# Second projection of a two-block kernel: stores from ScalarE's queue, two places for the states' buffers, three operands kept for the second pass

## The chip, the cores and the metric

One core of a Trainium2 chip runs the whole kernel. Its engines are TensorE (PE, matrix products; its weight load is listed apart as PEld), VectorE (DVE), ScalarE (ACT), GpSimd (POOL) and SyncE (SP), which only starts transfers. Each engine works through its own list of instructions in order, and engines wait for one another by semaphores. The transfers run on 16 DMA engines. On-chip memory (SBUF) has 128 partitions; products gather in eight banks of PSUM. The metric is the device time of one execution, in microseconds; lower is better.

## The reference, cut to what matters

The kernel computes two blocks on a sequence of 2048 rows, 1024 wide, in float32. The change touches the second block only: its large projection, the two recurrences of states that it feeds, and how their results reach memory.

```python
def hybrid_mixer(h, w_in, b_in, conv_w, conv_b, rpb, ml_norm_w, w_out):
    proj = h @ w_in + b_in                 # 2048 x 1024 by 1024 x 4624
    (na_q, na_k, na_v, na_z, ml_q, ml_k, ml_v, ml_o, ml_z,
     i_f, f_f, i_b, f_b) = jnp.split(proj, split_idx, axis=-1)
    na_out = neighbourhood_attention(na_q, na_k, na_v, rpb) * jax.nn.silu(na_z)
    qk = jax.nn.silu(centred_short_conv(jnp.concatenate([ml_q, ml_k], axis=-1), conv_w, conv_b))
    mq, mk = jnp.split(qk, 2, axis=-1)
    # mv = ml_v; four heads of 128, four gates per head pair
    h_fwd = mlstm_chunkwise(mq, mk, mv, i_f, f_f)
    h_bwd = flip(mlstm_chunkwise(flip(mq), flip(mk), flip(mv), flip(i_b), flip(f_b)))
    ...                                     # norm, gates ml_o and ml_z
    return jnp.concatenate([na_out, ml_out], axis=-1) @ w_out

# inside mlstm_chunkwise, one step from chunk to chunk:
    C_new = decay[..., None, None] * C + jnp.einsum('bhs,bhse,bhsd->bhed', w, v_c, k_c)
```

## The kernel before, in words

The programs of the five engines are written by hand, one loop per engine, and they follow one another in these stages: the first block (to about 650 us), the **rows** (products whose results lie row by row: `mv`, `nv`, `mo`), the **columns** (the second projection proper, from about 900 to 1563 us), the attention, and the tail. There is no scheduler: the order on an engine is the order of the calls in its loop.

**Float32 products.** Each operand is kept as a high part (a copy rounded to fp32r) and a low part (the source less the high part). `mm3` (L145 to L147) makes three matmuls of them. A split is thus one copy on ScalarE and one subtraction on VectorE or POOL.

**The columns.** There are 24 groups, g = 0 to 23. A group makes 256 output columns for half of the sequence (1024 positions) by a scheme with seven products in place of eight, so it has seven steps, s = 0 to 6, of 12 matmuls of 128x512. Groups 0 to 11 work on the first half of the sequence, groups 12 to 23 on the second; the switch at group 12 (`TURN`) is called the turn. Operand `A[s]` of a step is made from the group's raw weights (`wra` and `wrb`, 1 MB each, used in turn): sums on POOL (L1601), high parts on ScalarE (L1614), low parts on POOL (L1631) for steps 0 to 3 and on VectorE (L1631, L1628) for steps 4 to 6. These run one group ahead of the products. Operand `B[s]` depends on the half of the sequence alone. At the turn all seven are made anew during group 11 and the start of group 12: the normed rows `hT` are read again (`r_load`, `r21_load`), summed (L1751 to L1764), and split by `t_split_high` (L1775, ScalarE) and `t_split_low` (L1785, VectorE for s = 1, 2, 3, 6, POOL for s = 0, 4, 5).

**Results.** VectorE and ScalarE combine the seven products into four outputs per group; these are stored as `nqh`, `nql`, `nkh`, `nkl`, `nz`, `mzc` (`store`, L1916 to L1923) or, after a convolution of five taps on VectorE (L1993), as `mk` and `mq` (`conv_store`, L2010). All of them are issued on SP.

**Ticks.** `ticks` (L2014 to L2023) places the steps of two smaller recurrences between the steps of the projection. The **gates** (18 ticks) begin in group 1, four to a group, ahead of steps 0, 2, 3 and 5. The **states** (33 ticks, 31 steps i = 0 to 30) begin in group 16, on the same four places. A states step loads 128 keys (`skC`, from `mk`) and values (`sv`, from `mv`), turns the keys on TensorE (L2813), weights the values on POOL (`swv`, L2782), multiplies both on TensorE (L2801), updates `state` on VectorE (L2763), and stores it (`CD`, SP, L2728). From step 16 on the turned keys come back from memory (`kTD`). `skC`, `sv`, `swv` and `state` have one place each. The loads of a step are issued at the step's own tick.

**SP's own order** in a group: result stores, the load of the weights two groups ahead (`w_load(g + 2)` at s = 0), the states' loads and store. In group 23 it also issues the first loads of the attention (`early_sp` at L2282: 16 of `hd`, then `vm`, `z`, `tab`) at the places s = 0 to 3, each ahead or behind a tick.

**Start of the rows.** While the first block finishes its tiles 12 to 15 (each needs the residual rows `xr`, L767), the rows' first operands `wset` are already loaded (`iraw`, L1174, two buffers used in turn) and split (ScalarE L1204, VectorE L1209); `early` (L1105) says which of these jobs go with which tile.

## Time and profile before

| | us |
|---|---|
| median of 3 runs (lowest, highest) | 2062.34 (2061.27, 2065.9) |
| profiled execution, its own time | 2061.46 |
| its span in the profile | 2059.7 |
| TensorE busy in that span | 1867.5 (91%) |
| VectorE, ScalarE, POOL busy | 1177.5, 726.7, 842.7 |

The span runs from the first to the last instruction that the profiler saw; the execution's own time is 1.8 us longer. The mean granted clock of TensorE was 0.962 of full speed. A bracket at the end of a timeline row, as `[8.15 <-DVE L L2582]`, says that the engine was idle for 8.15 us before this instruction and that VectorE's work on `L`, issued by line 2582, released it. A row of SP's queue (SPq) is the time in which a transfer was issued, not the time it took.

### The profile page before, as it was taken

Reading aid. Unit: us, or ns where it says so; the run is one execution under the profiler, and the core shown is the slowest. Engines: PE = TensorE matmul, PEld = TensorE weight load, DVE = VectorE, ACT = ScalarE, POOL = GpSimd, SP = SyncE. Lnnn points to the kernel's source line nnn. Section 1 sums busy time; section 2 is a strip of 40 time slices with the busy share of each in tenths; the row PEclk is TensorE's granted clock in tenths of the full one; section 3 lists DMA queues with packets and bytes.
Section 4 is the critical chain, followed back from the end, with each engine's and each line's share of the span. In section 5 each row is a group of like instructions: output and inputs, shape, how many; then the busy total and the mean of one; then the engine's idle time right before and its main releaser. Section 6 shows DMA issues by size and latency. Waiting matters only on the chain. (4 is left out here: it accounts for less than half of the span.)

```text
span 2059.7 us, 27098 instructions
## 1 busy us (share of the span) xinstructions
PE 1867.5 (91%) x9721; PEld 1521.9 (74%) x9721; DVE 1177.5 (57%) x2223; ACT 726.7 (35%) x1466; POOL 842.7 (41%) x1063
## 2 busy tenths in 40 slices
PE   6999999989998999999889969587885999799998
PEld 5888777768887877887678847466674667588886
DVE  6564556555665311136878488563543676677664
ACT  5421212223443200124434444232321666655552
POOL 3122323214631100235556666443551787644442
PEclk9999999999999999999999989798997999999999
DMA  5233324346885532233334523455557567856763
GB/s 168 85 96 99 90 70 126 100 148 233 309 258 176 177 93 66 79 118 115 104 102 155 194 65 104 139 177 179 189 174 235 176 202 222 294 171 231 249 224 108
DMA packets 255986, 324.55 MB, mean 158 GB/s; under 512 B 41446, under 2 KB 172422, under 8 KB 255820
## 3 DMA queue, kind: packets, MB, share of 16 engines
q1 hardware_dynamic: 238524, 270.38, 42.2%
q0 software_dynamic: 15024, 48.24, 6.4%
q10 hardware_dynamic: 2304, 4.20, 0.5%
q8 instruction: 78, 1.28, 0.3%
q14 instruction: 56, 0.46, 0.1%
HBM read 215.68 MB, written 107.54 MB: 157 GB/s over the span
## 5 line engine op out<-in xcount | busy, mean ns | idle before, releaser
L145 PE MATMUL banks<-iT,A 128*128 128x512 f32 x672 | 275.3, 410 | 30.1 <-POOL A L1631 20.5
L146 PE MATMUL banks<-iT,A 128*128 128x512 f32 x672 | 269.3, 401 | 0.0
L147 PE MATMUL banks<-iT,A 128*128 128x512 f32 x672 | 268.3, 399 | 0.0
L145 PE MATMUL banks<-hT,wu 128*128 128x512 f32 x512 | 202.0, 394 | 1.5 <-DVE hT L217 1.5
L147 PE MATMUL banks<-hT,wu 128*128 128x512 f32 x512 | 200.2, 391 | 0.0
L146 PE MATMUL banks<-hT,wu 128*128 128x512 f32 x512 | 200.0, 391 | 0.0
L145 PEld LDWEIGHTS banks<-iT,A 128*128 128x128 f32 x672 | 132.1, 197 | 60.9 <-issue 18.7
L145 PE MATMUL banks<-wset,iT 128*128 128x512 f32 (+1 forms) x416 | 157.2, 378 | 6.5 <-DVE wset L1209 6.5
L146 PE MATMUL banks<-wset,iT 128*128 128x512 f32 (+1 forms) x416 | 156.4, 376 | 0.0
L147 PE MATMUL banks<-wset,iT 128*128 128x512 f32 (+1 forms) x416 | 156.4, 376 | 0.0
L147 PEld LDWEIGHTS banks<-iT,A 128*128 128x128 f32 x672 | 130.7, 195 | 28.8
L146 PEld LDWEIGHTS banks<-iT,A 128*128 128x128 f32 x672 | 131.4, 196 | 26.3
L1614 ACT ACTIVATE A<-As 128x512 fp32r<-128x512 f32 x96 | 60.1, 629 | 194.2 <-POOL As L1601 194.2
L145 PEld LDWEIGHTS banks<-hT,wu 128*128 128x128 f32 x512 | 96.7, 189 | 26.6 <-issue 3.6
L147 PEld LDWEIGHTS banks<-hT,wu 128*128 128x128 f32 x512 | 96.6, 189 | 20.5
L146 PEld LDWEIGHTS banks<-hT,wu 128*128 128x128 f32 x512 | 96.8, 189 | 19.7
L1631 POOL TENSOR_TENSOR A<-As,A 128x512 fp32r<-128x512 f32 x72 | 104.7, 1454 | 14.7 <-ACT A L1614 12.8
L1993 DVE SCALAR_TENSOR_TENSOR ca<-cu,cw,ca 128x1022 f32<-128x1022 f32 (+1 forms) x64 | 107.0, 1672 | 1.7
L2338 ACT ACTIVATE p<-s,ast 128x480 f32<-128x480 f32 (+1 forms) x128 | 83.7, 655 | 59.2 <-DVE ast L2368 59.1
L145 PE MATMUL banks<-ws,ys 128*128 128x512 f32 x256 | 100.8, 394 | 0.3 <-DVE sg L551 0.3
L1311 DVE TENSOR_TENSOR st<-banks,br 128x512 f32<-128x512 f32 x48 | 32.9, 689 | 117.9 <-PE banks L147 99.9
L147 PE MATMUL banks<-ws,ys 128*128 128x512 f32 x256 | 99.9, 390 | 0.0
(302 smaller groups left out, 4364.5 us busy)
## 6 DMA issues: line engine op xcount, KB each, us to landing
wa<-in_w_ada SPq DMA_DIRECT2D x48, 256.0 KB
wra<-in_w_in SPq DMA_DIRECT2D x12, 1024.0 KB, 6.9
wrb<-in_w_in SPq DMA_DIRECT2D x12, 1024.0 KB, 5.4
raw<-in_pool_in_w SPq DMA_DIRECT2D x16, 512.0 KB, 4.4
yT<-sg POOLq DMA_DIRECT2D x32, 256.0 KB, 2.9
oraw<-yT SPq DMA_DIRECT2D x32, 256.0 KB, 4.3
xr<-in_x SPq DMA_DIRECT2D x16, 512.0 KB, 3.7
h<-h POOLq DMA_DIRECT2D x16, 512.0 KB, 3.5
```

What stands on the lines that cost most here:

```text
L145: e.matmul(ps, lh, rh, start=first, stop=False)
L146: e.matmul(ps, lh, rl, start=False, stop=False)
L147: return e.matmul(ps, ll, rh, start=False, stop=last)
L1311: e.tensor_tensor(self.st[i % 2][:], self.pg(i), self.br[:], ALU.add).then_inc(*self.row_step.inc())
L1614: e.activation(self.A[s][:, 0], self.source(j, s), ACT.Copy, scale=-1.0 if s == 6 else 1.0).then_inc(*self.hi.inc())
L1631: e.tensor_tensor(self.A[s][:, 1], self.source(j, s), h, ALU.subtract).then_inc(*sem.inc())
L1993: e.scalar_tensor_tensor(out=a[:, left:right], in0=u[:, left + n:right + n], scalar=self.rows.cw[:, n, ch:ch + 1], in1=a[:, left:right], o ...
L2338: e.activation(self.pr[n % 8][:, 0:N], self.sr[n % 4][:, 0:N], ACT.Exp, bias=self.st[:, n, 0:1], scale=-1.0, accum_out=self.st[:, n, 1:2]) ...
```

## The change

Six things change, all of them in the second block.

1. The stores of the results (`store`, `conv_store`, 128 issues) leave SP's list and stand in ScalarE's, one place later than the work that they store.
2. `skC`, `sv`, `swv` and `state` get two places each. A step's loads are issued one tick ahead (`load(s + 1)`), and the store of a state is waited for only by the update two steps later. The room comes from the second weight buffer: from group 16 on (`ONE_RAW`) only `wra` is used, and `w_load` then goes one group ahead, behind the last low part of the group in work.
3. Three of the seven split operands of the second half, `B[0]`, `B[4]` and `B[5]`, are not made again. The rows' stage has the same values on chip; `keep_split` stores them to memory (`BD`, three times 2 MB) at the start of the `mo` rows, and `kept_load` reads them back in group 11 at s = 0, 4 and 5. Their splits on ScalarE (3 x 4 copies) and on POOL (3 x 4 subtractions) go.
4. The gates' ticks begin in group 3, three to a group, ahead of steps 1, 4 and 6.
5. With tile 15 of the first block SP issues two more of the rows' weight loads (`iraw`, jobs 6 and 7), which were issued behind the tiles.
6. The attention's ScalarE program waits at p = 1 for the states' stores in the first of their two places.

The core of the diff:

```diff
     def early_sp(self, e, w, m):
-        for n in range(*self.early.get(m, (0, 0))):
+        first, end = self.early.get(m, (0, 0))
+
+        for n in range(first, end + (2 if m == NT - 1 else 0)):
...
             for x in range(*self.ahead[n]):
-                self.load(e, w, x)
+                if n >= 2:
+                    self.load(e, w, x)
...
-    TURN, GATES0, STATES0 = 12, 1, 16
+    TURN, GATES0, STATES0, ONE_RAW = 12, 3, 16, 16
...
         if j >= 2:
-            w.wait_ge(*self.lo_p.ge(4 * (j - 2) + 4))
-            w.wait_ge(*self.lo_v.ge(3 * (j - 2) + 3))
+
+            p = j - 2 if j <= self.ONE_RAW else j - 1
+            w.wait_ge(*self.lo_p.ge(4 * p + 4))
+            w.wait_ge(*self.lo_v.ge(3 * p + 3))
...
         c = b * W + 2 * x * P
-        e.dma_start(self.wraw[j % 2][:], self.rows.win[:, :, c:c + 2 * P]).then_inc(*self.w_in[j % 2].inc())
+        e.dma_start(self.wr[self.raw_of(j)[0]][:], self.rows.win[:, :, c:c + 2 * P]).then_inc(*self.w_in[self.raw_of(j)[0]].inc())
...
+    def raw_of(self, j):
+
+        return (j % 2, j // 2 + 1) if j < self.ONE_RAW else (0, self.ONE_RAW // 2 + j - self.ONE_RAW + 1)
...
         if i == 0:
             self.w_load(e, w, 0)
+            self.keep_split(e, w)
...
+    def keep_split(self, e, w):
+        for i, s in enumerate(self.KEPT):
+            h = ((2, 0), (2, 1), (3, 1))[i]
+            for x in range(4):
+                w.wait_ge(*self.rows.lo.ge(self.rows.job["h", h[0], 2 * h[1] + x // 2] + 1))
+            e.dma_start(self.k.BD[i], self.rows.hk[h[0]][h[1]][:].bitcast(F32)).then_inc(*self.b_st.inc())
+
+    def kept_load(self, e, w, i):
+        self.b_free(w, self.KEPT[i])
+        w.wait_ge(*self.b_st.ge(3))
+        e.dma_start(self.B[self.KEPT[i]][:].bitcast(F32), self.k.BD[i]).then_inc(*self.b_in[i].inc())
...
-        for g0, n0, top in ((self.GATES0, states.g0 - 1, 18), (self.STATES0, states.s0, 32)):
-            if g >= g0 and s in (0, 2, 3, 5):
-                t = 4 * (g - g0) + (0, 2, 3, 5).index(s)
+        for g0, n0, top, at in ((self.GATES0, states.g0 - 1, 18, (1, 4, 6)), (self.STATES0, states.s0, 32, (0, 2, 3, 5))):
+            if g >= g0 and s in at:
+                t = len(at) * (g - g0) + at.index(s)
...
             for s in range(7):
                 if s == 0:
-                    self.store(e, w, g - 1, 2)
-                    if g != self.TURN - 1:
+                    if g + 2 <= self.ONE_RAW and g != self.TURN - 1:
                         self.w_load(e, w, g + 2)
+                    if g + 1 > self.ONE_RAW:
+                        self.w_load(e, w, g + 1)
                     if g == self.TURN - 2:
                         self.r_load(e, w)
                     if g == self.TURN - 1:
                         self.r21_load(e, w)
-                if s == 1:
-                    self.store(e, w, g - 1, 3)
-                    if g == self.TURN:
-
-                        self.w_load(e, w, g + 1)
-                if s == 3:
-                    self.conv_store(e, w, g - 1, 0)
-                if s == 5 and g < self.NG:
-                    self.store(e, w, g, 0)
-                if s == 6:
-                    if g < self.NG:
-                        self.store(e, w, g, 1)
-                    self.conv_store(e, w, g - 1, 1)
+                        self.kept_load(e, w, 0)
+                if s in (4, 5) and g == self.TURN - 1:
+                    self.kept_load(e, w, s - 3)
+                if s == 1 and g == self.TURN:
+
+                    self.w_load(e, w, g + 1)
                 for n in self.ticks(states, g, s):
...
+                if s == 1:
+                    self.store(e, w, g - 1, 3)
+                if s == 3:
+                    self.conv_store(e, w, g - 1, 0)
...
+                        self.store(e, w, g, 0)
                         self.post_act(e, w, g, 1)
                     if s == 5:
+                        self.store(e, w, g, 1)
                         self.post_act(e, w, g, 2)
                         self.first_tap(e, w, g, 0)
+                    if s == 6:
+                        self.store(e, w, g, 2)
                     if s >= 3:
                         self.a_high(e, w, j, s)
...
                 if g == self.TURN - 1:
-                    for x in {2: (2,), 3: (3, 1), 4: (4,), 5: (5,)}.get(s, ()):
+                    for x in {2: (2,), 3: (3, 1)}.get(s, ()):
                         self.t_split_high(e, w, x)
...
             j, turn = g + 1, g == self.TURN - 1
             for s in range(7):
-                if s == 0 and turn:
-                    self.t_split_low(e, w, 0)
-                if s == 0 and g == self.TURN:
...
+                if p == 1:
+                    self.states.first_stored(w)
                 for n in (2 * p, 2 * p + 1):
...
-        self.kC, self.kT = k.at("skC", 28, [P, 4, P]), k.at("skT", 30, [P, 4, P])
-        self.v, self.wv = k.at("sv", 125, [P, 4, P + 1]), k.at("swv", 108.125, [P, 4, P + 1])
-        self.state = k.at("state", 184, [P, 4, P + 1])
+        two = lambda name, a, b, n: [k.at(f"{name}{i}", x, [P, 4, n]) for i, x in enumerate((a, b))]
+        self.kC, self.kT = two("skC", 28, 96.125, P), k.at("skT", 30, [P, 4, P])
...
-        if 0 <= s < self.STEPS:
-            c, _, i = self.at(s)
-            cs = slice(c * P, (c + 1) * P)
-            if s == 0:
-                self.places(w)
-                self.cols.stored_all(w, "mk")
-                rows.stored_all(w, "mv")
-            if s < NT:
-                if s >= 1:
-                    w.wait_ge(*self.turned.ge(s))
-                e.dma_start(self.kC[:], k.s["mk"].rearrange("(h d) t -> d h t", d=P)[:, :, cs]).then_inc(*self.k_in.inc())
...
+            self.load(e, w, s + 1)
         s -= 2
         if 0 <= s < self.STEPS and s != NT - 1:
             c, d, i = self.at(s)
             w.wait_ge(*self.updated.ge(4 * i + 4))
-            e.dma_start(k.CD[c - 1 if d else c + 1, :, d], self.state[:]).then_inc(*self.cd_st.inc())
+            e.dma_start(k.CD[c - 1 if d else c + 1, :, d], self.state[i % 2][:]).then_inc(*self.cd_st[i % 2].inc())
+
+    def load(self, e, w, s):
+
+        k = self.k
+        c, _, i = self.at(s)
+        cs = slice(c * P, (c + 1) * P)
+        if s < NT:
+            if s >= 2:
+                w.wait_ge(*self.turned.ge(s - 1))
+            e.dma_start(self.kC[s % 2][:], k.s["mk"].rearrange("(h d) t -> d h t", d=P)[:, :, cs]).then_inc(*self.k_in[s % 2].inc())
+        elif s > NT:
+            w.wait_ge(*self.turned.ge(NT))
+            w.wait_ge(*self.kt_st.ge(NT))
+            if s >= NT + 2:
+                w.wait_ge(*self.product.ge(2 * (self.at(s - 2)[2] + 1)))
+            e.dma_start(self.keys(s)[:], k.kTD[c]).then_inc(*self.kt_in[s % 2].inc())
+        if s != NT - 1:
+            if i >= 2:
+                w.wait_ge(*self.weighed.ge(i - 1))
+            e.dma_start(self.v[i % 2][:, :, 0:P], k.s["mv"][cs, :].rearrange("t (h e) -> t h e", h=4)).then_inc(*self.v_in[i % 2].inc())
 
...
-            if i >= 1:
-
-                w.wait_ge(*self.cd_st.ge(i))
+            if i >= 2:
+
+                w.wait_ge(*self.cd_st[i % 2].ge(i // 2))
+            new, old = self.state[i % 2], self.state[(i + 1) % 2]
...
         if 0 <= s < self.STEPS and s != NT - 1:
             c, d, i = self.at(s)
-            w.wait_ge(*self.v_in.ge(i + 1))
-            if i >= 1:
-                w.wait_ge(*self.product.ge(2 * i))
+            w.wait_ge(*self.v_in[i % 2].ge(i // 2 + 1))
+            if i >= 2:
+                w.wait_ge(*self.product.ge(2 * i - 2))
             wT = self.k.gates_out[0]
-            e.tensor_tensor(self.wv[:], self.v[:], wT[:, 4 * d:4 * d + 4, c:c + 1].to_broadcast([P, 4, P + 1]),
+            e.tensor_tensor(self.wv[i % 2][:], self.v[i % 2][:], wT[:, 4 * d:4 * d + 4, c:c + 1].to_broadcast([P, 4, P + 1]),
```

SP's list where the first block ends. `xr` are the residual rows of its last tiles, `iraw` the raw weights for the rows' products; + and - mark what came and went:

```order
 L767 DMA xr_105<-in_x 128x1024
 L1174 DMA iraw_177_137<-in_w_in 128x8x128
+L1174 DMA iraw_176_136<-in_w_in 128x8x128
+L1174 DMA iraw_177_137<-in_w_in 128x8x128
 L767 DMA xr_105<-in_x 128x1024 x2
-L1174 DMA iraw_176_136<-in_w_in 128x8x128
-L1238 DMA br_142<-in_b_in 128x512
-L1174 DMA iraw_177_137<-in_w_in 128x8x128
+L1240 DMA br_142<-in_b_in 128x512
```

In the changed kernel two loads of 0.5 MB stand ahead of the last two `xr` loads. The lines of `iraw` are L1174 in both kernels.

SP's list in the states' stage, from the weight load of group 17 on, before:

```order
L1574 DMA wrb_7915<-in_w_in 128x8x256
L2713 DMA skC_7952<-mk 128x4x128
L2723 DMA sv_7954<-mv 128x4x128
L2728 DMA CD<-state_7956 128x516
L2713 DMA skC_7952<-mk 128x4x128
L2723 DMA sv_7954<-mv 128x4x128
L2728 DMA CD<-state_7956 128x516
L2010 DMA mq<-ca_238_7935 128x1026
L2713 DMA skC_7952<-mk 128x4x128
L2723 DMA sv_7954<-mv 128x4x128
L2728 DMA CD<-state_7956 128x516
L1916 DMA nkh<-cy_229_7926 128x512
```

And after, from the same place (the line numbers are those of the changed kernel; the numbers behind `skC`, `sv` and `state` tell the two places apart):

```order
L1578 DMA wra_7914<-in_w_in 128x8x256
L2751 DMA skC_296_7953<-mk 128x4x128
L2761 DMA sv_299_7956<-mv 128x4x128
L2741 DMA CD<-state_302_7959 128x516
L2751 DMA skC_295_7952<-mk 128x4x128
L2761 DMA sv_298_7955<-mv 128x4x128
L2741 DMA CD<-state_303_7960 128x516
L2751 DMA skC_296_7953<-mk 128x4x128
L2761 DMA sv_299_7956<-mv 128x4x128
L2741 DMA CD<-state_302_7959 128x516
```

The stores `mq`, `nkh` and the like are gone from the list, the weights always go to `wra`, and each pair of `skC` and `sv` is now that of the following step.

POOL's list at the turn, from the low part of `A[1]` for group 11 on, before:

```order
L1631 TENSOR_TENSOR A_203_7900<-As_209_7906,A_203_7900 128x512
L1785 TENSOR_TENSOR iT_166_126<-r_220_7917,iT_166_126 128x512 x4
L1601 TENSOR_TENSOR As_210_7907<-wra_7914 128x512
L1601 TENSOR_TENSOR As_209_7906<-As_210_7907,wra_7914 128x512
L1631 TENSOR_TENSOR A_202_7899<-wra_7914,A_202_7899 128x512
L1631 TENSOR_TENSOR A_204_7901<-As_210_7907,A_204_7901 128x512
L1601 TENSOR_TENSOR As_211_7908<-wra_7914 128x512
L1631 TENSOR_TENSOR A_205_7902<-As_211_7908,A_205_7902 128x512
L1785 TENSOR_TENSOR iT_167_127<-r_222_7919,iT_167_127 128x512 x4
L1601 TENSOR_TENSOR As_212_7909<-wra_7914,As_209_7906 128x512
L1631 TENSOR_TENSOR A_203_7900<-As_209_7906,A_203_7900 128x512
L1764 TENSOR_TENSOR Bs_216_7913<-r_221_7918,r_222_7919 128x512 x4
```

And after (L1614, L1644 and L1791 are L1601, L1631 and L1764 of before):

```order
L1644 TENSOR_TENSOR A_203_7900<-As_209_7906,A_203_7900 128x512
L1614 TENSOR_TENSOR As_210_7907<-wra_7914 128x512
L1614 TENSOR_TENSOR As_209_7906<-As_210_7907,wra_7914 128x512
L1644 TENSOR_TENSOR A_202_7899<-wra_7914,A_202_7899 128x512
L1644 TENSOR_TENSOR A_204_7901<-As_210_7907,A_204_7901 128x512
L1614 TENSOR_TENSOR As_211_7908<-wra_7914 128x512
L1644 TENSOR_TENSOR A_205_7902<-As_211_7908,A_205_7902 128x512
L1614 TENSOR_TENSOR As_212_7909<-wra_7914,As_209_7906 128x512
L1644 TENSOR_TENSOR A_203_7900<-As_209_7906,A_203_7900 128x512
L1791 TENSOR_TENSOR Bs_216_7913<-r_221_7918,r_222_7919 128x512 x4
```

The two groups of four L1785 subtractions are gone from in between; four more behind L1764 went as well.

## Rows read from the trace of the kernel before

**Rows 1.** The page's first part: busy time, share of the span, instructions.
```profile
PE 1867.5 (91%) x9721; PEld 1521.9 (74%) x9721; DVE 1177.5 (57%) x2223; ACT 726.7 (35%) x1466; POOL 842.7 (41%) x1063
```

**Rows 2.** Busy time of each engine in the states' stage, TensorE clock, DMA share, GB/s.
```profile
1302.00:1592.00 290.00, 207.63 (x978) 172.19 (x978) 130.58 (x251) 69.95 (x114) 115.12 (x97) 0.87 0.60 185
```

**Rows 3.** What TensorE waits for from 1302 to 1592 us: total, times, longest.
```profile
PE banks L2813 <- DMA skC<-mk: 39.8, 8, 18.8
PE banks L2801 <- DVE state L2763: 24.6, 2, 22.2
PE banks L2801 <- POOL swv L2782: 18.0, 8, 3.7
```

**Rows 4.** Timeline at the gates: start, us, engine, line, operation, idle before.
```profile
998.67 0.58 PE L2626 MATMUL banks<-ident,L 128*1 128x128 f32 x2 [8.15 <-DVE L L2582]
...
1038.67 0.48 PE L2638 MATMUL banks<-ident,u 128*128 128x128 f32 x1 [5.23 <-DVE wT L2610]
...
1088.41 1.78 DVE L1628 SCALAR_TENSOR_TENSOR A<-wra,A 128x512 fp32r<-128x512 f32 x1
```

**Rows 5.** Timeline at the turn, TensorE, then POOL, VectorE and SP's queue.
```profile
1210.42 0.76 PE L145 MATMUL banks<-iT,A 128*128 128x512 f32 x1 [13.49 <-POOL A L1631]
...
1225.42 0.76 PE L145 MATMUL banks<-iT,A 128*128 128x512 f32 x1 [6.35 <-DVE iT L1785]
...
1243.68 0.47 PE L145 MATMUL banks<-iT,A 128*128 128x512 f32 x1 [3.01 <-POOL A L1631]
...
1200.98 6.27 POOL L1785 TENSOR_TENSOR iT<-r,iT 128x512 fp32r<-128x512 f32 x4 [6.39 <-ACT iT L1775]
...
1201.02 6.77 DVE L1785 TENSOR_TENSOR iT<-r,iT 128x512 fp32r<-128x512 f32 x4
1225.59 2.49 DVE L1785 TENSOR_TENSOR iT<-Bs,iT 128x512 fp32r<-128x512 f32 x4
...
1226.21 0.46 SPq L1574 DMA_DIRECT2D wrb<-in_w_in  x1
```

**Rows 6.** Timeline of the states' stage, TensorE, then VectorE and SP's queue.
```profile
1321.52 1.11 PE L2813 MATMUL banks<-ident,skC 128*128 128x128 f32 x4 [18.83 <-DMA skC<-mk]
...
1358.02 1.12 PE L2813 MATMUL banks<-ident,skC 128*128 128x128 f32 x4 [4.93 <-DMA skC<-mk]
...
1350.78 0.69 DVE L1628 SCALAR_TENSOR_TENSOR A<-wrb,A 128x512 fp32r<-128x512 f32 x1
...
1351.54 0.37 SPq L1574 DMA_DIRECT2D wrb<-in_w_in  x1
1351.96 0.58 SPq L2713 DMA_DIRECT2D skC<-mk  x1
```

**Rows 7.** Timeline at the end of the projection, TensorE, POOL and SP's queue.
```profile
1579.14 2.06 PE L2801 MATMUL banks<-swv,skC 128*128 128x129 f32 x8 [22.24 <-DVE state L2763]
...
1577.73 1.05 POOL L2782 TENSOR_TENSOR swv<-sv,wT 128x516 f32<-128x516 f32 x1 [25.38 <-DMA sv<-mv]
...
1549.21 0.32 SPq L2253 DMA_DIRECT2D hd<-nqh  x1
...
1566.31 1.23 SPq L2728 DMA_DIRECT2D CD<-state  x1
```

**Rows 8.** Timeline where the row products start, SP's queue, VectorE, ScalarE.
```profile
621.22 11.65 SPq L767 DMA_DIRECT2D xr<-in_x  x2
...
630.08 1.22 DVE L1209 TENSOR_TENSOR wset<-iraw,wset 128x1024 fp32r<-128x1024 f32 x1
631.22 1.28 DVE L851 TENSOR_TENSOR hr<-banks,xr 128x512 f32<-128x512 f32 x2
...
643.55 1.06 ACT L799 ACTIVATE h<-hr 128x1024 f32<-128x1024 f32 x1 [8.63 <-DMA h<-h]
```

**Rows 9.** Transfers by name: count, KB each, median us from issue to landing.
```profile
wra<-in_w_in SPq DMA_DIRECT2D x12, 1024.0 KB, 6.9
...
xr<-in_x SPq DMA_DIRECT2D x16, 512.0 KB, 3.7
```

103 lines of the change are left out of this document (51 added, 52 removed).

## The prediction

> **What bounds the kernel now.** I read the page's engine shares first. TensorE is busy for 1867.5 of 2059.7 us [rows 1], so 192 us of the span are its own gaps, and only work that closes such gaps, or lets its clock rise, can shorten the kernel. The 40 slices and TensorE's timeline then say where the gaps of the changed stages lie: two at the gates' ticks, a cluster at the turn, and most in the states' stage, where TensorE was busy for 207.6 of 290 us at a granted clock of 0.87 [rows 2]. The waits of that stretch name three causes: keys that had not landed (39.8 us in 8 waits, one of them 18.8), the state (24.6 us, nearly all of it one wait of 22.2) and the weighted values from POOL (18.0 us in 8) [rows 3]. I last read the other engines and SP's queue beside each gap, for what each waited for in turn. The reader is to see that no stage here is bound by an engine's throughput; each gap is an operand made or loaded too late.
>
> **The gates (part 4).** The two gaps are 8.15 and 5.23 us [rows 4], 13.4 in all. Both arise because four ticks a group, two of them ahead of neighbouring steps 2 and 3, follow one another faster than VectorE answers. Three ticks a group with two or three steps between them give each answer at least 5.4 us (a step is 12 matmuls of 0.227 us, 2.7 us, with no gap), so I count both gaps as gone, and about 2 us for the clock that falls around them. But the ticks now run to group 8, and one lands ahead of step 1 of group 6. VectorE is late there: the low part of `A[6]` for group 6, its last work of group 5, ends at 1088.41 + 1.78 = 1090.2 [rows 4], 12.1 us after TensorE began group 6 (1078.1 in its timeline) and 9.4 after step 1 was due. A tick whose answer stands behind it waits 9.4 us if VectorE is as late as before and nothing if it is in time; without the old ticks' work in that group it is a little less late, and I take 6. Sum: -13.4 - 2 + 6 = -9.4, **-9**. Bounds: 0, where each new tick waits as an old one did, and -18, where no new wait arises and the clock gives 4.6 back.
>
> **The turn (part 3).** The gaps in order are 13.49, 0.72, 6.35, 3.01 and 1.33 us, 24.9 in all; the three large ones are in [rows 5]. The first one ends when POOL has made the low part of `A[1]` at 1210.3. POOL was late because it first waited 6.39 us for ScalarE's high part of `B[4]` and then took 6.27 us for its low part; both go. What is next is VectorE's low part of `B[1]`: it began at 1201.02, beside POOL's subtractions, and its four took 6.77 us, 1.69 each; the four at 1225.59, with POOL idle, took 2.49 us, 0.62 each [rows 5]. Without POOL beside it, it ends at about 1204.5 and step 1 begins there, 5.9 earlier. The same faster splits bring forward those of `B[2]` and `B[3]`, so the waits of 0.72 and 6.35 fall to about 2. The 3.01 comes of the weights of group 13, which SP could only issue at 1226.21 [rows 5], since POOL had to be through with `B[0]` and `B[4]` and the sums; the wait for its low parts goes and the load can start more than 15 us earlier. So about 7.6 of the gap at step 1, and at most 2 behind it, stay: 24.9 - 9.6 = 15.3, and 2 us for the clock: **-17**. The added transfers have to be early enough. 1 MB lands in 6.9 us [rows 9], so 2 MB should in some 14. `B[0]` is issued at step 0 of group 11 and needed 19 us later; `B[4]` and `B[5]` are issued at steps 4 and 5, some 17 us and more ahead of their use, one behind the other: a reserve of 3 to 5 us, which the stores no longer on SP protect. The stores to `BD` start at about 854 us, where the page's slice shows 79 GB/s, some 40 us ahead of the first reuse of their room; I cost them at nothing, and at up to 10 if that cover fails. Bounds: -4, where the reads of `B[4]` and `B[5]` come late and VectorE's splits stay slow, and -27, where all gaps go.
>
> **The states (parts 1 and 2).** Of the 39.8 us for keys [rows 3], the first wait of 18.8 ends with the first load after `mk` is stored [rows 6]; the last convolution of `mk` sets it, and a second place can't bring that forward. I keep it whole. The other seven, 21.0 us, are loads issued at their own tick: 1351.96 issued, TensorE free again at 1358.02 after 4.93 idle [rows 6]. A load one tick ahead has at least 2.7 us more and mostly 5.4; their waits are 4.93 at most, so all go: -21.0. The 18.0 for weighted values are a chain on POOL (two sums, two low parts, then `swv`) that starts anew in each group; the second place frees `swv` from the product before it, but not from POOL's order. I count them as unchanged, and +2, since a tick that no longer waits for keys arrives earlier at POOL. The wait of 22.2 is the end: TensorE's last-but-one product at 1579.14 waits for the update at 1578.39, that for the store `CD`, which was issued at 1566.31 behind 16 `hd` loads that began at 1549.21, and `sv` likewise only let POOL go at 1577.73 [rows 7]. With two places the update no longer waits for the store of the step before, and the values are loaded a tick ahead. But the last pair is still issued behind that crowd, at the place of the 1565 to 1566 rows, and lands where `sv` did, at 1577.7. It is needed one tick later than before: TensorE was idle from 1579.14 - 22.24 = 1556.9, and comes to the next tick after two more steps (5.4), two ticks of some 2 us (2.06 for the product [rows 7]) and a short `swv` wait, at 1566.9. The 24.6 fall to 10.8: -13.8. Clock: the stretch ran at 0.87 [rows 2]; with 33 us fewer gaps I give back 5 us, from 13% of 207.6 (27 us) a fifth.
>
> Part 2 has a price. One weight buffer means that the load of group g + 1 starts once group g's last low part is made. At 1350.78 VectorE made it 1.3 us after TensorE began group 17 (1349.5), and SP issued the weights for the group after at 1351.54 [rows 6]. Plus 6.9 [rows 9] the weights land 9 us into a group of 19. ScalarE's first copy of them stands ahead of step 2, 5.4 us in: they come up to 3.6 late to it, and the low parts that follow have 12 us before TensorE needs them. That is hidden in most groups; I take +3 over seven groups, where the chain into `swv` is pushed. The issues on ScalarE, 0.3 to 0.4 us each as on SP (0.32 for an `hd` row [rows 7]), add 4 to 6 of them to a group of 19 us on an engine busy 35% of the span; nothing waits for them, 0. Sum: -21.0 + 2 - 13.8 - 5 + 3 = -34.8, of which I keep **-33** for small waits that replace the seven. Bounds: +29 (the 62 us of the third rival on top) and -55.
>
> On the stores' move the rows say this: the first `skC` wait ends at 1321.52, while wait and load stand behind result stores and a load of 1 MB in the same queue. If only SP's list were at fault, ScalarE's issue would free about 2 us there. The Trainium skill, "DMA: Bandwidth & Descriptors", section "Issuing engines are not separate DMA queues", says that transfers issued from different engines share the same 16 DMA engines, and that spreading them saves only issue time. By that rule the move alone is worth nothing here, and the 18.8 stays; by a rule of separate queues the sum would be 2 us lower. I follow the first, and it changes neither a rival nor the range.
>
> **The start of the rows (part 5).** This one costs. The load of job 7 takes the buffer of job 5, so it waits for VectorE's low part of job 5, 630.08 + 1.22 = 631.3 [rows 8], and the `xr` load for tile 14, issued at 621.22 before, now stands behind it. It lands 3.7 us later (its median [rows 9]), at 635.1, where VectorE's addition of it ran at 631.22. The chain through `h` to ScalarE at 643.55 [rows 8] moves by the same 3.9, and TensorE's rows behind it: **+4**. The weights that come earlier were not what TensorE waited for. Bounds: 0 and +8 (tile 15's `xr` moving as well, with its own 4).
>
> **Sum.** -9 - 17 - 33 + 4 = -55. The profiled execution took 2061.46, so the changed kernel takes 2006.5 in such an execution; the median of the runs is 0.9 above it: 2007. The bounds added up give +33 (0 - 4 + 29 + 8) and -100 (-18 - 27 - 55 + 0); they are unlikely to fall the same way all at once.
>
> **Rivals.** First, *more*: the 18.8 falls too, because `mk`'s store no longer stands behind other stores on SP and the values are loaded ahead, and the `swv` waits halve, since the product two steps back frees the place. That is -55 - 9 - 9 and 2 of clock: -75, 1987. For it speaks that 18.0 us in 8 waits is a lot for a chain that has slack in other groups; against it the order on POOL, which is unchanged.
>
> Second, *the turn gives little*: `B[4]` and `B[5]` come late, or VectorE's late splits, not POOL, are what holds step 1 (both engines were busy with splits at 1201 [rows 5]). -4 in place of -17: 2020. For it speaks that VectorE's part starts at 1201.02 whatever POOL does.
>
> Third, *slower*: the single weight buffer. Where VectorE is 12 us late at a group's end, as it was by 10 to 12 at 1088.41 [rows 4], the load lands 12 + 6.9 = 18.9 into the group, and while it is needed at 10.1: four POOL operations of 1.57 (6.27 for four [rows 5]), ScalarE's copies and the links between them, 9 in all, have to fit before the group's end at 19.05. That is 8.8 us late, seven times over, 62 us. The sum is then +7, 2069. It decides from about 7.9 us late a group. Against it: the 1.3 us of 1350.78 [rows 6], and that VectorE is late only in groups with a convolution or two posts behind it.
>
> Fourth, *nothing*: the gaps move to the next link, VectorE, whose share is 57% on average but more in these stages [rows 1]: 2062.
>
> **How the numbers follow.** 0.55 for the forecast, whose own range is 1995 to 2020; 0.17 for more; 0.20 for the turn; 0.05 for slower; 0.03 for nothing. What a measurement of this kernel can tell from no change is about 0.2%, 4 us. The first three cases are faster: 0.92, from which I take 0.01 for their tails. The fourth is the 0.03 of no change. Slower has its 0.05 and that 0.01. The range is 1978 to 2035: it holds the forecast, *more* and the turn's case with their own scatter, and leaves out the two others (0.08) and the far tails, about 0.15 in all.
>
> **What would show it.** In the profile after: no gap of over 6 us at a gates' tick, one of about 6 in group 6; step 1 of group 12 released by VectorE's `iT`, and TensorE's gaps at the turn below 12 us in sum; a first wait for `skC` of 17 to 19 and no other above 2; `swv` waits of 16 to 22 us; the wait near the end 9 to 13 us, released by `sv` or POOL and not by `CD`; `h` on ScalarE 4 us later at the rows' start; a clock in the states' stage of 0.9 or more. I am wrong if `wra` waits appear on ScalarE or POOL in groups 17 to 23 that reach TensorE, or if `B[4]`'s load lands after step 4 of group 12 begins.

## The result, and the profile after

The changed kernel takes 2043.99 us (median of 4 runs, 2041.6 to 2049.98), the kernel before 2064.05 in the same comparison. The ratio is 0.9908, 95% interval 0.9882 to 0.9934: 14 to 24 us faster, where the forecast said 55. The profiled execution of the changed kernel was its slowest (2049.98), so stages are compared here, not spans. Its mean clock was also the lowest of its four runs (0.958 against 0.964 to 0.966), so its stages are a little long.

The page of the changed kernel, first part, and TensorE's stretch from group 16 to the attention (columns as in [rows 1] and [rows 2]), the same stretch of the kernel before ahead of that of the changed one:

```profile
PE 1870.7 (91%) x9721; PEld 1524.7 (74%) x9721; DVE 1165.9 (57%) x2223; ACT 722.4 (35%) x1454; POOL 824.8 (40%) x1052
...
1299.80:1591.30 291.50, 209.13 (x978) 173.34 (x976) 132.15 (x251) 69.95 (x114) 117.29 (x98) 0.87 0.60 184
...
1301.90:1578.40 276.50, 206.75 (x977) 172.43 (x975) 133.43 (x250) 70.44 (x114) 117.86 (x99) 0.86 0.64 199
```

TensorE runs the same 9721 instructions and is busy for 1870.7 us, 1867.5 before [rows 1]. The stretch, 291.5 us before (the first product of group 16 to the first of the attention), takes 276.5. Its mean clock of 0.86 is no better than the 0.87 before, but TensorE's busy time for the same products fell by 2.4 us, from 209.1 to 206.8: about half of the 5 us that I gave back for the clock. What TensorE waits for there, as in [rows 3]:

```profile
PE banks L2848 <- DMA skC<-mk: 25.3, 2, 18.8
PE banks L2836 <- POOL swv L2817: 22.9, 6, 10.6
PE banks L2836 <- DVE state L2797: 20.1, 2, 19.0
```

The seven small waits for keys (21.0) have become one of 6.4; for the other six that part did what it should. The waits for weighted values grew from 18.0 to 22.9, and the wait at the end shrank only from 24.6 to 20.1. Where they lie, with the gaps that answer to [rows 4] and [rows 5], is in TensorE's timeline of the changed kernel:

```profile
1084.97 0.58 PE L2653 MATMUL banks<-gones,R 1*128 1x1 f32 x2 [7.84 <-DVE R L2617]
...
1216.11 0.76 PE L145 MATMUL banks<-iT,A 128*128 128x512 f32 x1 [11.53 <-DVE iT L1808]
...
1243.07 0.71 PE L145 MATMUL banks<-iT,A 128*128 128x512 f32 x1 [4.61 <-POOL A L1644]
...
1323.63 1.12 PE L2848 MATMUL banks<-ident,skC 128*128 128x128 f32 x4 [18.82 <-DMA skC<-mk]
...
1398.07 1.12 PE L2848 MATMUL banks<-ident,skC 128*128 128x128 f32 x4 [6.43 <-DMA skC<-mk]
...
1465.96 2.09 PE L2836 MATMUL banks<-swv,skC 128*128 128x129 f32 x8 [10.64 <-POOL swv L2817]
...
1571.88 2.06 PE L2836 MATMUL banks<-swv,skT 128*128 128x129 f32 x8 [19.01 <-DVE state L2797]
```

The two old gaps at the gates are gone and one of 7.84 stands in group 6. Step 1 of group 12 is released by VectorE, and the 3.01 of group 13 is now 4.61. The first wait for keys is 18.82, as before. One large wait is new, 10.64 us for weighted values in group 20. The other, 6.43 us for keys in group 18, stands where the longest of the seven stood, which the prediction read as 4.93 at most [rows 6]. In the kernel before it was:

```profile
1397.97 1.11 PE L2813 MATMUL banks<-ident,skC 128*128 128x128 f32 x4 [7.14 <-DMA skC<-mk]
```

For all kernels below the stages were measured alike, by counting TensorE's products (84 a group) in the trace; "to 12" is from the start of group 0 to that of group 12, and so on; the last column runs to the attention's first product. Times in us; the ratio is to the kernel before, run in the same comparison. Kernels whose name begins with s_ are stores_sp (the changed kernel with its result stores back on SP) and one edit more; those with b_ are the kernel before and one edit. best1, best2 and best3 also have the stores on SP; the others are the changed kernel and one edit.

| kernel | to 12 | 12 to 16 | 16 to 17 | 17 to 23 | 23 to attention | median | ratio, 95% interval |
|---|---|---|---|---|---|---|---|
| before | 256.5 | 105.8 | 49.5 | 194.7 | 47.3 | 2061 to 2064 | 1 |
| changed | 262.5 | 100.2 | 49.1 | 182.6 | 44.8 | 2044.0 | 0.9908 (0.9882 to 0.9934) |
| gates_old | 257.9 | 100.1 | 46.5 | 180.1 | 45.1 | 2040.8 | 0.9887 (0.9854 to 0.9921) |
| stores_sp | 254.4 | 99.2 | 48.4 | 173.2 | 44.5 | 2025.8 | 0.9823 (0.9792 to 0.9854) |
| end_late | 260.1 | 99.1 | 49.3 | 182.7 | 36.3 | 2047.1 | 0.9922 (0.9896 to 0.9948) |
| b_single | 256.7 | 107.4 | 48.6 | 197.6 | 47.3 | 2061.7 | 0.9995 (0.9981 to 1.001) |
| s_turn_swap | 255.1 | 92.8 | 47.2 | 173.7 | 43.8 | 2018.5 | 0.9792 (0.9778 to 0.9807) |
| s_quiet | 254.4 | 99.4 | 46.9 | 174.4 | 41.7 | 2025.9 | 0.9832 (0.9813 to 0.985) |
| s_gates_old | 256.2 | 100.2 | 48.9 | 173.3 | 40.7 | 2029.2 | 0.9846 (0.983 to 0.9863) |
| s_end_mid | 254.8 | 99.4 | 47.5 | 174.5 | 32.7 | 2019.9 | 0.98 (0.9785 to 0.9815) |
| store_behind | 257.6 | 97.4 | 46.1 | 177.5 | 44.6 | 2031.0 | 0.9851 (0.9837 to 0.9866) |
| b_stores_act | 258.3 | 104.5 | 49.1 | 203.3 | 48.6 | 2070.3 | 1.0042 (1.0027 to 1.0057) |
| s_no_kept | 254.9 | 105.3 | 49.1 | 173.3 | 42.3 | 2033.9 | 0.9871 (0.9853 to 0.9889) |
| best1 | 254.9 | 92.9 | 44.1 | 190.2 | 32.4 | 2029.5 | 0.9858 (0.9832 to 0.9883) |
| best2 | 254.8 | 92.8 | 48.2 | 175.5 | 34.0 | 2017.8 | 0.9792 (0.9777 to 0.9806) |
| best3 | 255.1 | 92.9 | 46.9 | 172.0 | 34.8 | 2011.9 | 0.9758 (0.9742 to 0.9775) |
| s_rows_back | 254.7 | 99.0 | 48.3 | 175.2 | 42.4 | 2028.5 | 0.984 (0.9821 to 0.9859) |

Intervals of 0.0015 to 0.0034 are 3 to 7 us; a difference of 2 us between two kernels is told by a stage or not at all. Each stage is read from one execution. How far that carries is seen in end_late, which is the changed kernel up to group 23: it took 260.1 to group 12, where the changed kernel took 262.5.

### The profile page after: what moved, and what is told of

It reads as the page before. It is cut to its first block and busy times, and to the rows that moved or that the text cites. A ratio compares the mean times of both kernels' runs of the same rounds, so it can differ in the third digit from the quotient of the medians.

```text
span 2048.1 us, 27030 instructions
## 1 busy us (share of the span) xinstructions
PE 1870.7 (91%) x9721; PEld 1524.7 (74%) x9721; DVE 1165.9 (57%) x2223; ACT 722.4 (35%) x1454; POOL 824.8 (40%) x1052
## 5 line engine op out<-in xcount | busy, mean ns | idle before, releaser
L1644 POOL TENSOR_TENSOR A<-As,A 128x512 fp32r<-128x512 f32 x72 | 103.2, 1434 | 15.5 <-ACT A L1627 13.6
L1614 POOL TENSOR_TENSOR As<-wra 128x512 f32<-128x512 f32 x32 | 50.5, 1577 | 126.3 <-PE banks L147 88.4
```

The lines of the kernel that those rows point to most:

```text
L1614: e.tensor_tensor(low[x], i0, i1, op).then_inc(*self.s_add.inc())
L1644: e.tensor_tensor(self.A[s][:, 1], self.source(j, s), h, ALU.subtract).then_inc(*sem.inc())
```

## The experiments

### Stores back on SP (stores_sp)

```diff
     def act(self, e, w, states):
...
-                if s == 1:
-                    self.store(e, w, g - 1, 3)
...
                     if s == 4:
-                        self.store(e, w, g, 0)
                         self.post_act(e, w, g, 1)
...
     def sp(self, e, w, att, states):
...
                 if s == 0:
+                    self.store(e, w, g - 1, 2)
...
+                if s == 5 and g < self.NG:
+                    self.store(e, w, g, 0)
```

> The changed kernel with only the result stores put back into SP's list, at their old places. Theory S (ScalarE's waits for its own stores delay its copies for the next group): the stretch from group 0 to group 12 shrinks by 5 us or more from 262.5, the small waits of 1.2 to 2.2 us for POOL's low part of A[1] go, and the kernel takes 2036 to 2040. Theory P (the ticks' places are the loss): the stretch stays within 2 us of 262.5 and the kernel within 3 us of 2044 in that part; in the states' stage SP's list gets longer again, which can cost up to 5 us there.

Measured: 18 us faster than the changed kernel (2025.8 against 2044.0; the intervals of the ratios don't touch). 8 us of it lie before group 12 (6 if end_late's 260.1 is taken), 9 in groups 17 to 22. This is the edit that I had at 0 us. The small waits for POOL's `A[1]` up to group 12 did not go, as theory S had it; they fell from 9.7 to 7.4 us in sum. ScalarE and SP in the changed kernel show how the move costs; TensorE is already in group 18, ScalarE still at the end of its list for group 17:

```profile
1384.00 0.44 ACTq L2032 DMA_DIRECT2D mq<-ca  x1
1384.49 0.46 ACTq L1938 DMA_DIRECT2D nkh<-cy  x1
1384.98 0.98 ACTq L1940 DMA_DIRECT2D nkl<-cy  x1
1386.29 0.63 ACT L1627 ACTIVATE A<-wra 128x512 fp32r<-128x512 f32 x1 [2.69 <-issue]
...
1386.96 0.69 DVE L1641 SCALAR_TENSOR_TENSOR A<-wra,A 128x512 fp32r<-128x512 f32 x1 [3.08 <-ACT A L1627]
...
1387.73 0.37 SPq L1578 DMA_DIRECT2D wra<-in_w_in  x1
1388.14 0.99 SPq L2751 DMA_DIRECT2D skC<-mk  x1
```

And the same places with the stores on SP:

```profile
1369.43 0.63 ACT L1627 ACTIVATE A<-wra 128x512 fp32r<-128x512 f32 x1 [0.41 <-ACT skT L2774]
...
1370.86 0.55 SPq L1578 DMA_DIRECT2D wra<-in_w_in  x1
...
1380.48 1.11 PE L2848 MATMUL banks<-ident,skC 128*128 128x128 f32 x4 [3.45 <-DMA skC<-mk]
...
1444.28 2.09 PE L2836 MATMUL banks<-swv,skC 128*128 128x129 f32 x8 [6.54 <-POOL swv L2817]
```

With the stores in its list ScalarE issues `mq`, `nkh` and `nkl` (0.44 + 0.46 + 0.98 us) ahead of its copy of `A[6]` for group 18, and stands idle 2.69 us there. VectorE's last low part waits 3.08 for that copy, SP's weight load waits for the low part, and the keys stand behind the weights in SP's list. SP issues the weights of group 19 at 8.4 us after group 18 began (1387.73 - 1379.3), against 5.3 with the stores on SP (1370.86 - 1365.6). The waits in TensorE, in groups 18 and 20, are 6.43 and 10.64 against 3.45 and 6.54. The recorded expectations name these two places by the weights loaded there, groups 19 and 21.

### The move alone (b_stores_act), and the stores behind the copies (store_behind)

b_stores_act is the kernel before with ScalarE's half of the diff above put in and SP's taken out. store_behind, on the changed kernel, in ScalarE's loop:

```diff
-                if s == 1:
-                    self.store(e, w, g - 1, 3)
...
                     if s == 4:
-                        self.store(e, w, g, 0)
                         self.post_act(e, w, g, 1)
                     if s == 5:
-                        self.store(e, w, g, 1)
...
-                    if s == 6:
-                        self.store(e, w, g, 2)
                     if s >= 3:
                         self.a_high(e, w, j, s)
+                    if s >= 4:
+                        self.store(e, w, g, s - 4)
                 if s == 2:
+                    self.store(e, w, g - 1, 3)
```

> The kernel before with only the move of the result stores to ScalarE's list, at the places of the changed kernel. Theory H or I (the move is a loss by itself, wherever it stands): 10 us and more slower than before, 2072 to 2082, with the small waits for POOL's low part of A[1] in the first half. Rival (the loss comes of the move together with the new ticks or the single weight buffer): within 4 us of 2062.

> The changed kernel, its result stores still in ScalarE's list, but each behind ScalarE's copy for the next group of the same step, not ahead of it and of the next output's work (and the fourth behind the copies of step 2). The stores back on SP made the kernel 18 us faster. Theory H (what costs is that ScalarE stands waiting for VectorE's part of a result, 0.7 us and more each time, ahead of work that TensorE needs; the issue itself is cheap): most of the 18 us comes back, from group 0 to group 12 it takes 254 to 257 us instead of 262.5, and the kernel takes 2028 to 2034. Theory I (the issues themselves, 0.33 to 1.13 us each on ScalarE, cost it): less than a third comes back, and the kernel takes 2038 to 2044.

Measured: the move alone makes the kernel before slower, 1.0042 (0.27 to 0.57%), 9 us and a little less than the 10 expected. So the move costs by itself, and about twice as much in the changed kernel. The single weight buffer is not what doubles it. From group 17 to 23, where that buffer applies, the move costs 8.6 us alone (203.3 against 194.7) and 9.4 in the changed kernel (182.6 against 173.2), and with both buffers TensorE waits longer in the same two groups, 18 and 20 (7.14 and 3.70 in the kernel before):

```profile
1397.23 1.11 PE L2811 MATMUL banks<-ident,skC 128*128 128x128 f32 x4 [9.71 <-DMA skC<-mk]
...
1477.09 2.09 PE L2799 MATMUL banks<-swv,skT 128*128 128x129 f32 x8 [9.28 <-POOL swv L2780]
```

The difference lies up to group 12: with the gates' old ticks the move costs 1.8 us there (258.3 against 256.5), with the new ones 6 to 8.

The move is 112 issues, not 128: 16 others (`kTD`) stood on ScalarE before. store_behind has all of them there, 96 of the 112 behind the copies and the 16 of `mk` and `mq` in their place, and takes 2031: 13 of the 18 us came back, and its interval doesn't touch that of the changed kernel. What cost was mostly where the issues stood, ahead of work that TensorE's next group needs. At most the other 5 can be the issues themselves, and they are not clear of the intervals. How the 13 divide into waits for VectorE and issue time ahead of the copies is not told apart: the new place takes away both.

### The gates' ticks (gates_old, s_gates_old)

```diff
-    TURN, GATES0, STATES0, ONE_RAW = 12, 3, 16, 16
+    TURN, GATES0, STATES0, ONE_RAW = 12, 1, 16, 16
...
-        for g0, n0, top, at in ((self.GATES0, states.g0 - 1, 18, (1, 4, 6)), (self.STATES0, states.s0, 32, (0, 2, 3, 5))):
+        for g0, n0, top, at in ((self.GATES0, states.g0 - 1, 18, (0, 2, 3, 5)), (self.STATES0, states.s0, 32, (0, 2, 3, 5))):
```

> The changed kernel with only the gates' ticks put back to where they were (from group 1, four to a group, ahead of steps 0, 2, 3 and 5). From the start of group 0 to the start of group 12 TensorE took 256.5 us before and 262.5 after, where I had forecast 247. Theory P (the new places of the ticks are the loss: one wait of 7.84 us in group 6, and small waits for POOL's low part of A[1] in eight groups): this stretch comes back to about 256 to 258 us, the two old waits of about 8 and 5 us return, and the kernel takes about 5 us less, 2039. Theory S (the stores in ScalarE's list are the loss, since ScalarE then waits for VectorE's low parts of the results ahead of its copies): the stretch stays long, 262 to 270, since the old waits return on top of it, and the kernel takes 2044 to 2052.

> The version with the stores back on SP, and the gates' ticks back in groups 1 to 5. With the stores on ScalarE the old places were 4.6 us shorter from group 0 to group 12 (257.9 against 262.5). With the stores on SP the new places take 254.4. If the places' effect is independent of the stores, this version takes 249 to 252 there and the kernel about 2021. Rival (the new places are right once ScalarE doesn't hold up VectorE: the old ones have waits of 8 and 5 us, the new ones 6 and 2): it takes 256 to 258 there, and the kernel 2028.

Measured: with the stores on ScalarE the old places are 4.6 us shorter up to group 12 (2.2 against end_late), and the ratios' intervals overlap. With the stores on SP it turns round, as the rival had it: the new places are 1.8 us shorter in the stage (254.4 against 256.2) and 0.0023 in the ratio, whose intervals overlap. The two parts are not independent. With the stores on SP and the new places the gaps are 6.02 at the tick of group 6, 2.17 in group 5, and five of 0.9 to 1.7 for POOL's `A[1]`, where s_gates_old has one of 1.35; I had priced the first, and none of the others. TensorE's waits up to group 12 are 18.4 us in sum in stores_sp and 19.1 in s_gates_old.

### The turn (s_no_kept, s_quiet, s_turn_swap)

All three are built on stores_sp. s_no_kept gives `t_split_high`, `t_split_low` and their calls for s = 0, 4 and 5 back, and takes `keep_split` and `kept_load` out. The other two, s_quiet in POOL's loop:

```diff
                 if s == 6 and turn:
+                    w.wait_ge(*self.tl_v.ge(16 + 4))
                     self.t_sum(e, w, 6)
```

and s_turn_swap in SP's loop:

```diff
                 if s == 0:
+                    if g == self.TURN:
+                        self.w_load(e, w, g + 1)
                     if g + 2 <= self.ONE_RAW and g != self.TURN - 1:
                         self.w_load(e, w, g + 2)
...
-                if s == 1 and g == self.TURN:
-                    self.w_load(e, w, g + 1)
```

> The version with the stores back on SP, without part 3: the seven split operands are all made again at the turn, nothing is kept in memory. From the start of group 12 to that of group 13 the kernel before took 43.8 us, this version with part 3 takes 34.0. If part 3 is worth that: 42 to 45 us there again, about 6 to 8 us in the time of the kernel (part is given back in group 13), 2032 to 2034. Rival (the change at the turn came of the stores leaving SP's list or of the new gates, not of part 3): 34 to 37 us there and 2026 to 2028.

> The version with the stores back on SP, and POOL's four sums for B[6] held back until VectorE has made the low part of B[1]. In the changed kernel VectorE's four sums before it took 5.72 us beside POOL's work, where the same four took 2.49 us before, when POOL stood idle; and TensorE waited 11.53 us at step 1 of group 12 for that low part. Theory C (contention with POOL took back what the removed splits gave): with POOL's sums held back the 11.53 falls by 2 to 3.5 us, and the kernel takes 2 to 3 us less, unless B[6] or the weights of group 13, which now come later, give it back. Rival (the chain of VectorE's list, not POOL beside it, sets this wait): it stays within 1 us of 11.5, and the waits behind it grow.

> The version with the stores back on SP, and at the turn the load of group 13's weights issued ahead of that of group 14's. In the changed kernel the load for group 13 stands behind the one for group 14, which waits for VectorE's last low part of group 12 (1221.0), so it goes out at 1222.2, lands at 1231.4, and TensorE waits 4.61 us at step 1 of group 13. Theory O (SP's order is the reason): the load goes out about 10 us earlier, when POOL's sums are done (1212.1 in the changed kernel), the 4.61 us wait goes, and from the start of group 12 to that of group 14 the kernel takes 3 to 5 us less. Rival (VectorE and ScalarE are late there anyway, since they make A[4] to A[6] and B's parts at the same time): the wait goes by less than 1 us, the time stays.

Part 3 is worth what was expected: without it 44.8 us from group 12 to 13, with it 34.0, and 8 us in the kernel. My forecast had 17 for the turn with it. VectorE's work ahead of step 1 of group 12 in the kernel before (first fence; the four L1785 that follow it are in [rows 5]) and after shows the first reason why it was less:

```profile
1195.65 2.49 DVE L1759 TENSOR_TENSOR r<-r,Bs 128x512 f32<-128x512 f32 x4
```

```profile
1203.87 5.72 DVE L1786 TENSOR_TENSOR r<-r,Bs 128x512 f32<-128x512 f32 x4
1213.48 2.49 DVE L1808 TENSOR_TENSOR iT<-r,iT 128x512 fp32r<-128x512 f32 x4
...
1203.47 1.61 POOL L1644 TENSOR_TENSOR A<-As,A 128x512 fp32r<-128x512 f32 x1
1205.87 6.25 POOL L1791 TENSOR_TENSOR Bs<-r,r 128x512 f32<-128x512 f32 x4 [0.78 <-DVE r L1786]
```

The low parts do take 2.49 us now, not 6.77. But the four sums ahead of them take 5.72, where they took 2.49: POOL, which stood waiting at that moment before, now runs its own work beside them. s_quiet confirms it and shows that it isn't worth mending: the sums took 3.57 us, the wait 8.37 in place of 11.53, and the next wait grew from 0.38 to 2.28; from group 12 to 13 34.7 against 34.0, no gain.

The second reason is SP's order. In the changed kernel and with the two loads swapped:

```profile
1221.76 0.38 SPq L1578 DMA_DIRECT2D wra<-in_w_in  x1
1222.19 0.58 SPq L1578 DMA_DIRECT2D wrb<-in_w_in  x1
```

```profile
1214.28 0.50 SPq L1578 DMA_DIRECT2D wrb<-in_w_in  x1
1215.72 0.37 SPq L1578 DMA_DIRECT2D wra<-in_w_in  x1
...
1232.45 0.47 PE L145 MATMUL banks<-iT,A 128*128 128x512 f32 x1 [0.37 <-POOL A L1644]
```

The load for group 13 (`wrb`) stood behind that for group 14, which waits for group 12's last low part. Counted from the start of group 12, it goes out after 18.6 us in s_turn_swap (1214.28 - 1195.7), against 20.5 in the changed kernel and 23.3 in stores_sp. It lands after 24.1 us, where it landed after 29.7 and 29.8: 5.6 us from issue ahead of the other load, 9.2 and 6.5 behind it. The wait of 4.61 us for `A[1]` becomes 0.37, and from 12 to 16 the kernel takes 92.8 us, not 99.2: 6.4 us, 7 in the median. The load went out 5 us earlier and not the 10 expected. In s_turn_swap POOL's sums were done at 1206.1, but ahead of the load SP's list holds a result store (`mzc`) that waited for VectorE until 1213.8.

### The end of the projection (end_late, s_end_mid)

end_late, in SP's loop:

```diff
-                    att.early_sp(e, w, s)
+                    for x in {3: (0, 1, 2), 4: (4,)}.get(s, ()):
+                        att.early_sp(e, w, x)
```

s_end_mid, where `early_sp(.., 0)` issues 8 of the 16 `hd` loads and `early_sp(.., 5)` the other 8:

```diff
-                    att.early_sp(e, w, s)
+                    for x in {0: (0,), 2: (5,), 3: (2, 1), 4: (4,)}.get(s, ()):
+                        att.early_sp(e, w, x)
```

> The changed kernel with only the first loads of the attention (hd, vm, z, tab) moved in SP's list from steps 0 to 2 of group 23 to step 3, behind the last pair of states loads and the state's store. In the changed kernel TensorE waits 19.0 us at the last-but-one tick; the last values were issued at 1558.11 behind 6 MB and landed at 1570.6. Theory Q (that queue of transfers is the whole wait): the wait falls below 3 us, and the attention starts about 1562 instead of 1578.4, unless its own loads, now issued some 10 us later, come late themselves; the kernel takes 2028 to 2034. Rival (the wait only moves to the attention's own loads, which need the same 28 us from issue): the last ticks no longer wait, but the first attention products wait 10 us or more for hd, and the kernel takes 2038 to 2044.

> The version with the stores back on SP, and the first loads of the attention split up: 8 of the 16 hd loads behind the tick of step 0 of group 23 as now, the other 8 behind the tick of step 2 (so behind the last pair of states loads), then tab, vm and z behind the tick of step 3. With all of them moved behind step 3 the 19 us wait went, but TensorE then waited 13.3 us for hd and 11.2 for the work on tab. Theory Q (what counts is how many bytes stand ahead of the last values and of the state's store): the wait at the last-but-one tick falls from 19.4 to about 5, TensorE then waits some 8 us for hd or tab, and the attention starts 3 to 8 us earlier after group 23 begins than 44.8. Rival (the bytes of this stretch bound it, whatever their order: 6 MB and more at 250 GB/s need 25 to 30 us): the attention's second product starts no earlier, within 2 us, and the time stays.

TensorE in end_late, and in s_end_mid:

```profile
1563.63 1.97 PE L2488 MATMUL banks<-hd 64*128 64x320 f32 x12 [13.33 <-DMA hd<-nkl]
1576.79 1.57 PE L2488 MATMUL banks<-hd 64*128 64x480 f32 x6 [11.19 <-DVE ast L2389]
```

```profile
1535.79 1.68 PE L2839 MATMUL banks<-swv,skT 128*128 128x129 f32 x8 [2.59 <-DVE state L2800]
1546.60 1.97 PE L2490 MATMUL banks<-hd 64*128 64x320 f32 x12 [5.32 <-DVE state L2800]
1551.15 2.37 PE L2490 MATMUL banks<-hd 64*128 64x480 f32 x10 [2.58 <-DVE ast L2391]
```

With everything behind the last states loads the 19 us wait only moved to `hd` (13.33) and VectorE's work on `tab` (11.19): the rival held, and no time was gained (2047.1 against 2044.0, intervals overlap). Split in two, the wait at the tick is 2.59 and that ahead of the attention's first product 5.32, for the last state and not for `hd`, and the attention begins 32.7 us after group 23 instead of 44.5: 12 us earlier, more than the 3 to 8 of theory Q, whose wait of 5 was 2.6. Only 6 us remain in the median, and the intervals overlap. Where the rest goes is seen in best2 below, which is s_turn_swap with this edit. Its end is 9.8 us shorter, but from the attention's first product to the end of the span it takes 473.4 us against 466.2. In the first 30 us of that, s_turn_swap and then best2:

```profile
1553.20:1583.20 30.00, 27.64 (x241) 19.57 (x240) 20.66 (x69) 19.96 (x51) 19.79 (x45) 0.89 0.71 204
...
1545.70:1575.70 30.00, 23.75 (x170) 16.61 (x170) 15.51 (x52) 15.70 (x40) 17.19 (x38) 0.67 0.83 231
```

The attention began sooner and was held up sooner: in best2 TensorE waits 3.33 us for VectorE's `ast` and 2.55 for POOL's `e` there, in s_turn_swap 1.84 and under 1, and fewer products ran, at a clock of 0.67 instead of 0.89.

### The single weight buffer (b_single, best1, best2, best3)

b_single is the kernel before with `ONE_RAW`, `raw_of` and the changed `w_load` and nothing else. best1, best2 and best3 are stores_sp, s_turn_swap and s_end_mid in one; best1 has the weight load behind the tick instead of ahead of it:

```diff
-                    if g + 1 > self.ONE_RAW:
-                        self.w_load(e, w, g + 1)
...
+                if s == 0 and g + 1 > self.ONE_RAW:
+                    self.w_load(e, w, g + 1)
```

and best3 loads half of it earlier:

```diff
+    def w_first_half(self, e, w, j):
...
+        w.wait_ge(*self.s_add.ge(4 * (j - 1) + 3))
+        w.wait_ge(*self.lo_p.ge(4 * (j - 1) + 1))
...
+        e.dma_start(self.wr[0][:, 0:4], self.rows.win[:, 0:4, c:c + 2 * P]).then_inc(*self.w_in[0].inc())
...
+                if s == 5:
+                    self.w_first_half(e, w, g + 2)
```

> The kernel before with only one part of the change: from group 16 on one buffer for the raw weights, with the load one group ahead. Theory W (the single buffer has a price, as the late groups 19 and 21 of the changed kernel show, where a load issued 8.2 to 8.4 us into the group held POOL's whole chain and, in SP's list, the states' loads): the states' stage from group 16 to the attention gets 10 to 25 us longer than 270 us, with waits for skC and swv in the groups behind those of nk, and the kernel takes 2073 to 2088. Rival (the price is hidden, as my forecast's +3 had it): the stage gets 0 to 5 us longer and the kernel takes 2062 to 2068.

> All that gained so far together: the changed kernel with the stores on SP, the weights of group 13 loaded first at the turn, the attention's first loads split up behind the last states loads, and, new, from group 16 on the weight load of a group behind the states' tick of its step 0 in SP's list (so that keys and values don't wait behind VectorE's last low part of the group). Sum of the single effects: 2026 - 6 - 5 = 2015. Theory L (a wait at the head of SP's list is what the keys waited for in group 19): the 3.4 us wait for skC in group 19 goes too, and the kernel takes 2009 to 2013. Rival (the weights then land later and POOL's chain with them): the waits for swv grow by as much or more, 2015 to 2020.

> The changed kernel with the stores on SP, group 13's weights first at the turn, and the attention's first loads split up; the weight loads of groups 17 to 23 back ahead of the tick in SP's list. The version that had them behind the tick was 2029, with swv waits of 8.3, 10.6, 7.2 and 6.3 us in place of 6.9 and 2.7. If that position was its whole loss: 2013 to 2016, with one swv wait near 7. Rival (the two other changes don't add up): 2018 to 2024.

> The same as best2, but from group 17 on each weight load is cut in two: the half that only the first sums and A[0] read is loaded at step 5 two groups ahead, as soon as POOL has read it, and only the other 0.5 MB is issued where the whole was. Theory W (the single weight buffer still costs: the load begins when VectorE has made the last low part, and its landing is the head of POOL's chain into swv): the load that counts is 0.5 MB and lands 2 to 4 us sooner, the wait of about 7 us for swv in group 21 and the 3.4 for skC in group 19 fall by that much, and the kernel takes 3 to 8 us less than best2. Rival (only the moment at which it can be issued counts, or the DMA engines are so busy that half a load lands as late): within 2 us of best2.

Put into the kernel before, the single buffer costs nothing in the time (0.9995). The stage from group 17 to 23 is 2.9 us longer, but that is not the price that I forecast at 3: TensorE's waits there are 36.9 us in sum against 39.0 before, and that kernel loses its time to keys anyway. In best1 SP issued the weights in group 21 at 1462.43, 6.6 us after the group began, in best2 3.0 us after (1459.75 - 1456.7):

```profile
1462.43 0.38 SPq L1578 DMA_DIRECT2D wra<-in_w_in  x1
```

```profile
1459.75 0.38 SPq L1578 DMA_DIRECT2D wra<-in_w_in  x1
```

SP reached the load only when the tick's own load and store had been let go. best1 pays 14.7 us for it from group 17 to 23, in waits for `swv` of 8.31, 10.62, 7.19 and 6.27. The first wait for keys was 14.6 in it, not 18.6, and the key wait in group 18 was gone; theory L was right on that and wrong on the sum. Cut in two, the 14 half loads of best3 land in 5.3 us in the median. The seven of them that count, issued where the whole was, land in 4.2, and the seven whole ones of best2 in 6.6. Best3's own lines (its nine whole loads are those of the earlier groups):

```profile
wra<-in_w_in SPq DMA_DIRECT2D x9, 1024.0 KB, 6.6
wra<-in_w_in SPq DMA_DIRECT2D x14, 512.0 KB, 5.3
```

best3 takes 2011.9 us, 5.8 less than best2, with waits of 0.50 for keys in group 18 (3.25) and 5.01 for weighted values in group 20 (7.14), and intervals that don't touch. The single buffer did cost, once other waits were gone. best3 is faster than both kernels, by 2.4% and 1.6%. best2, at 2017.8, shows that the single effects don't quite add up (2015 expected): it is no faster than s_turn_swap in the ratio.

### The rows' early loads (s_rows_back)

```diff
-        for n in range(first, end + (2 if m == NT - 1 else 0)):
+        for n in range(first, end):
...
-                if n >= 2:
-                    self.load(e, w, x)
+                self.load(e, w, x)
```

> The version with the stores on SP, without part 5: the weight loads of jobs 6 and 7 of the rows stand again behind the last two xr loads. My forecast had part 5 as a loss of 4 us; the profile of the changed kernel shows ScalarE's work on the last tile 0.8 us earlier than before, although the tile ahead of it is 3.2 us later. If part 5 costs nothing, because the last tile has slack: within 2 us of 2026, and ScalarE's last L799 at the same distance from the rows' start. If it costs what I said: 2022. If it gains: 2027 to 2029.

Measured: 2028.5, ratio 0.984 against 0.9823; the intervals overlap, and the medians tell neither the loss of 4 us nor a gain. The changed kernel's rows that answer to [rows 8]:

```profile
629.63 6.48 SPq L767 DMA_DIRECT2D xr<-in_x  x2
...
634.45 1.29 DVE L851 TENSOR_TENSOR hr<-banks,xr 128x512 f32<-128x512 f32 x2 [5.26 <-issue]
641.48 1.28 DVE L851 TENSOR_TENSOR hr<-banks,xr 128x512 f32<-128x512 f32 x2
...
642.79 1.06 ACT L799 ACTIVATE h<-hr 128x1024 f32<-128x1024 f32 x1 [4.63 <-DVE hr L851]
```

SP's `xr` moved 8.4 us later and the addition of tile 14 3.2, near the forecast's 3.9 (5.26 us of idle stand ahead of it). But ScalarE's work on tile 15 is at 642.79, not 647.5: the 8.63 us in which it waited for `h` before [rows 8] covered most of it, and the forecast read them as part of the chain.

The start times of two traces differ by a few us from earlier stages alone, so distances tell more. From ScalarE's work on tile 11 (L799) to that on tile 15, the 13 traces with part 5 show 41.3 to 43.4 us, 42.1 in the mean. The four without it show 36.9 (s_rows_back), 37.9 (b_stores_act), 38.8 (b_single) and 41.5 (before). To the start of group 0 the means are 336.0 and 333.3 us. By the traces part 5 costs about 3 us. Its comparison with the kernel before alone hides that, since the kernel before is the slowest of the four. From tile 13 to tile 15, the chain that the forecast had, it costs 1.3 us; the rest lies ahead of tile 13.

## Why the prediction was wrong, point by point

**The stores on ScalarE: this step failed, 18 us.** I wrote that the issues on ScalarE were 0.3 to 0.4 us each, that "nothing waits for them, 0". stores_sp shows 18 us, b_stores_act 9 us with nothing else changed. What I left out was to ask, for each store in ScalarE's list, what it waits for and what stands behind it. It waits for VectorE's part of a result, and behind it stand the copies from which VectorE makes the last low parts of the next group. The price fell where the forecast had two other terms: in the stage of the gates (6 to 8 us) and in that of the states (9).

**The gates: -9 forecast.** The wait of 6 us in group 6 was right (6.02 with the stores on SP, 7.84 with them on ScalarE), though group 6 began at 1077.4 and VectorE was 12.8 us late by that, not 12.1. The step that failed was that no other wait would arise. With the stores on SP there is one of 2.17 in group 5, and the waits for POOL's `A[1]` are 4.7 us more; with the 6.02 they took back nearly all of the 13.4. The new places are worth 1.8 us in the stage with the stores on SP, and cost 2 to 5 with them on ScalarE.

**The turn: -17 forecast, 6.7 us from group 12 to 14.** Two steps failed. Step 1 was to start at 1204.5 "without POOL beside it"; POOL's other work moved beside VectorE's sums instead, and the gap stayed 11.5 where I had left 7.6. And I let the load for group 13 start 15 us earlier without looking at what stood ahead of it in SP's list; s_turn_swap gives the 6 us that this cost. The kept operands themselves were in time, their stores and reads cost nothing that the trace shows, and part 3 is worth 8 us (s_no_kept). The second rival named the right place, VectorE's splits, and its -4 for the turn was nearer than my -17.

**The states: -33 forecast, -15 measured, -25 with the stores on SP.** Right were the first wait of 18.8 (18.82), the end of the small waits for keys in nearly all groups, and the waits for weighted values (18.9 with the stores on SP, 20 forecast). Mis-sized were the end, 19 in place of 10.8, since TensorE got there sooner and the values landed 3 us later after group 23 began (37.0 against 33.7); the clock, 5 forecast, where busy time fell by 2.4 (by 5.3 with the stores on SP, to 203.8); the one wait for keys that stayed; and the single buffer. The third rival, slower by the single buffer, described what happened in two groups of seven: with VectorE's last low part late, weights 8.4 us into the group, 6.43 and 10.64 us of waits. But b_stores_act has 9.71 and 9.28 us in the same groups with both buffers, and with the stores back on SP 7.1 of the 17.1 us go: such waits need no single buffer. The rival's condition was 12 us in every group, and that didn't occur.

**The start of the rows: +4 forecast, about +3 by the traces.** The size was near, partly by luck: the chain from tile 14 to ScalarE at 643.55 had slack and gave 1.3, and the rest came ahead of tile 13, where the forecast didn't look.

**The sum.** By the runs: 18 us for the stores, 10 for the turn, 7 for the gates and 8 for the states beside the stores' part, less 1 for the rows, make 42; the forecast missed by 37. The 5 between them are within what the intervals and single traces tell. The range ended at 2035 because I had taken the one edit that was asked to save only issue time as free. The Trainium skill's rule, "DMA: Bandwidth & Descriptors", section "Issuing engines are not separate DMA queues", held for the gain (none: the first wait for keys was 18.83 us before, 18.82 with the stores on ScalarE and 18.78 with them back on SP); it says nothing of what an issue holds up on the engine that makes it, which is what decided here.

## What to carry to other kernels

A transfer's issue is an instruction like any other in its engine's list: ask what it waits for and who waits for what stands behind it, before moving it from an idle engine to one that feeds the bottleneck; if it must go there, put it behind the work that others need. A buffer taken away shows no price as long as something else is waited for, so price it again in the version in which those waits are gone. And when a helper engine is relieved, look for what its next work will run beside.

## What the runs showed of the hardware

VectorE's subtraction of 128x512 takes 0.62 us alone and 1.4 to 1.7 beside POOL's work: four took 2.49 us alone, 5.72 beside POOL's sums in the changed kernel, and 6.77 beside its subtractions [rows 5]. That was known from the rows before; new was that the slowdown moves with POOL's list rather than vanish. A load of half the bytes (0.5 MB in best3 for 1 MB in best2), issued at the same places, landed in 4.2 us instead of 6.6, more than half. And in the changed kernel issues on ScalarE within 0.5 us of another took up to 1.13 us each, 0.59 in the mean of 27; the others took 0.33 in the mean.
